# Issuing the small level-score products of a gated linear recurrence between the steps of a dense product

## What was changed

The list of steps is reordered in the second half of the recurrence. M keeps TensorE's four transposes. Its 20 small matmuls are issued inside one dense product for each head, some after each of that product's k steps: I(1,1,0) for head (0,0), F(1,1,2) for (0,1), V(0,2) for (1,0) and KP(0,0,0) for (1,1). DVE's merging becomes a step of its own, MS. GpSimd waits, before it makes the low parts of weight groups 9 and 10, until DVE's level chain of head (1,0) and (1,1) has ended.

```diff
--- before.py
+++ after.py
@@ -81,15 +81,15 @@
     s += [("XN",)] + block_steps(0)
 
     s += [("W", 5), ("L", 0, 0), ("LE", 0, 0), ("LL", 0, 0), ("F", 1, 0, 0), ("FE", 1, 0, 0)] + input_steps(1, 0)
-    s += [("M", 0, 0), ("LA", 0, 1), ("T", 1, 0, 0), ("L", 0, 1), ("I", 1, 1, 0), ("F", 1, 1, 0), ("FE", 1, 1, 0), ("F", 1, 0, 1), ("T", 1, 1, 0), ("FE", 1, 0, 1), ("U", 0, 0)]
-    s += [("LE", 0, 1), ("LL", 0, 1), ("I", 1, 1, 1), ("O", 0, 0), ("S", 1, 0), ("IE", 1, 1), ("F", 1, 1, 1)]
-    s += [("T", 1, 0, 1), ("FE", 1, 1, 1), ("F", 1, 0, 2), ("M", 0, 1), ("T", 1, 1, 1), ("FE", 1, 0, 2), ("F", 1, 1, 2), ("U", 0, 1), ("S", 1, 1)]
-    s += [("T", 1, 0, 2), ("FE", 1, 1, 2), ("O", 0, 1)] + input_steps(1, 2) + [("T", 1, 1, 2)] + block_steps(1)
-
-    s += [("W", 9), ("L", 1, 0), ("LE", 1, 0), ("V", 0, 0), ("LL", 1, 0), ("V", 0, 1), ("V", 0, 2), ("M", 1, 0), ("LA", 1, 1), ("L", 1, 1), ("V", 0, 3), ("U", 1, 0)]
+    s += [("M", 0, 0), ("I", 1, 1, 0), ("MS", 0, 0), ("LA", 0, 1), ("T", 1, 0, 0), ("F", 1, 0, 1), ("L", 0, 1), ("F", 1, 1, 0), ("FE", 1, 1, 0), ("U", 0, 0)]
+    s += [("I", 1, 1, 1), ("T", 1, 1, 0), ("FE", 1, 0, 1), ("LE", 0, 1), ("LL", 0, 1), ("O", 0, 0), ("S", 1, 0), ("IE", 1, 1), ("F", 1, 1, 1)]
+    s += [("T", 1, 0, 1), ("FE", 1, 1, 1), ("F", 1, 0, 2), ("T", 1, 1, 1), ("FE", 1, 0, 2), ("M", 0, 1), ("F", 1, 1, 2), ("MS", 0, 1), ("S", 1, 1)]
+    s += [("T", 1, 0, 2), ("FE", 1, 1, 2), ("U", 0, 1), ("I", 1, 2, 0), ("O", 0, 1), ("I", 1, 2, 1), ("IE", 1, 2), ("T", 1, 1, 2)] + block_steps(1)
+
+    s += [("L", 1, 0), ("LE", 1, 0), ("V", 0, 0), ("LL", 1, 0), ("V", 0, 1), ("W", 9), ("M", 1, 0), ("V", 0, 2), ("MS", 1, 0), ("LA", 1, 1), ("L", 1, 1), ("V", 0, 3), ("U", 1, 0)]
     s += [("LE", 1, 1), ("V", 0, 4), ("O", 1, 0), ("LL", 1, 1), ("V", 0, 5), ("WD", 10), ("W", 10), ("ZA", 0, 0), ("ZA", 0, 1), ("ZE", 0)]
 
-    s += [("WD", 11), ("M", 1, 1), ("KP", 0, 0, 0), ("U", 1, 1), ("KP", 0, 0, 1), ("O", 1, 1), ("RT",), ("K", 0, 0)]
+    s += [("WD", 11), ("M", 1, 1), ("KP", 0, 0, 0), ("MS", 1, 1), ("U", 1, 1), ("KP", 0, 0, 1), ("O", 1, 1), ("RT",), ("K", 0, 0)]
     s += [("W", 11)]
     for hg in range(2):
         g = 10 + 2 * hg
@@ -126,7 +126,11 @@
 LAST_USE.update({8: ("V", 0, 5), 9: ("ZA", 0, 1), 10: ("K", 0, 2), 11: ("QA", 0), 12: ("K", 1, 2), 13: ("QA", 1), 14: ("V", 1, 5), 15: ("ZA", 1, 1)})
 FREE_AFTER = {n + 2: step for n, step in LAST_USE.items()}
 FREE_AFTER.update({18: ("SC", 7), 19: ("SC", 15)})
-F_PAST = [s for s in STEPS if s[0] == "F" and s[3] < PAST]
+F_PAST = [("F",) + s[1:] for s in STEPS if s[0] == "FE"]
+
+
+BESIDE = {("I", 1, 1, 0): (0, 0), ("F", 1, 1, 2): (0, 1), ("V", 0, 2): (1, 0), ("KP", 0, 0, 0): (1, 1)}
+LEVEL_PRODUCTS = 20
 KT_USES = [s for s in STEPS if s[0] in "TM"]
 ROPED = [s for s in STEPS if s[0] in ("K", "QA")]
 VALUED = [s for s in STEPS if s[0] == "V" or s[0] == "ZA" and s[2] == 1]
@@ -502,7 +506,14 @@
                 if k % PIECE == PIECE - 1 and k < KT - 1:
                     last.then_inc(S["w_spent"], 1)
 
-            def product(dst, lhs, rhs, new_group=None, last_use=False):
+            def level_products(step, k, tiles=1, tile=0):
+
+                if step in BESIDE:
+                    first, end = (LEVEL_PRODUCTS * (tile * KT + k + i) // (tiles * KT) for i in range(2))
+                    for i in range(first, end):
+                        level_product(*BESIDE[step], i)
+
+            def product(dst, lhs, rhs, new_group=None, last_use=False, beside=None):
 
                 for k in range(KT):
                     w_wait(new_group, k)
@@ -513,6 +524,8 @@
                     last = nc.tensor.matmul(dst, a_lo, b_hi, start=False, stop=(k == KT - 1))
                     if last_use:
                         spent(last, k)
+                    if beside:
+                        level_products(beside[0], k, *beside[1:])
                 return last
 
             def products(dsts, lhs, rhs, group, last_use=False):
@@ -569,6 +582,7 @@
                             last.then_inc(S["f_mm"], 1)
                     if j == PAST and z == 1:
                         spent(last, k)
+                    level_products(("F", p, z, j), k)
 
             def turn_keys(p, z, j):
                 use = KT_USES.index(("T", p, z, j))
@@ -592,7 +606,7 @@
                     last = products(dsts, lambda i, k: state_tile(j, tiles[i], k), lambda i, k: w(k), 4 * p + 1 if j == 0 else None, j == PAST)
                 else:
                     for i, t in enumerate(tiles):
-                        last = product(dsts[i], lambda k: state_tile(j, t, k), w)
+                        last = product(dsts[i], lambda k: state_tile(j, t, k), w, beside=(("I", p, j, b), 2, i))
                 last.then_inc(S["i_mm"], 1)
 
             def states(p, j):
@@ -635,23 +649,23 @@
                 else:
                     pe.wait_ge(S["u_done"], 4 * KT)
 
-                def tile(ap, c):
-                    return ap[:, c * P:c * P + P]
-
                 for c in range(4):
-                    last = nc.tensor.transpose(bank[4][:, c * P:c * P + P], tile(k_level[128], c), ident[:, :])
+                    last = nc.tensor.transpose(bank[4][:, c * P:c * P + P], k_level[128][:, c * P:c * P + P], ident[:, :])
                 last.then_inc(S["kt_mm"], 1)
+
+            def level_product(p, z, i):
+
                 q_level = {8: q8, 16: q16, 32: q32, 64: q64}
-                for l in range(5):
-                    for c in range(4):
-                        queries_ = slice(c * NEAR, c * NEAR + NEAR)
-                        if l == 0:
-                            last = nc.tensor.matmul(level_out(0)[:, c, :], tile(kbase, c), qbase[:, queries_], start=True, stop=True)
-                        else:
-                            h = LEVELS[l - 1]
-                            dst = level_out(l)[:, c, :].rearrange("p (n h) -> p n h", h=h // 2)
-                            last = nc.tensor.matmul(dst, tile(k_level[h], c), later(q_level[h][:, queries_], h), start=True, stop=True)
-                last.then_inc(S["lev_mm"], 1)
+                l, c = divmod(i, 4)
+                queries_, keys_ = slice(c * NEAR, c * NEAR + NEAR), slice(c * P, c * P + P)
+                if l == 0:
+                    last = nc.tensor.matmul(level_out(0)[:, c, :], kbase[:, keys_], qbase[:, queries_], start=True, stop=True)
+                else:
+                    h = LEVELS[l - 1]
+                    dst = level_out(l)[:, c, :].rearrange("p (n h) -> p n h", h=h // 2)
+                    last = nc.tensor.matmul(dst, k_level[h][:, keys_], later(q_level[h][:, queries_], h), start=True, stop=True)
+                if i == LEVEL_PRODUCTS - 1:
+                    last.then_inc(S["lev_mm"], 1)
 
             def updates(p, z):
                 n = nth("U", p, z)
@@ -689,7 +703,7 @@
                     last = products(dsts, lambda i, k: key_tile(tiles[i], k), lambda i, k: w(k), 8 + 6 * hg)
                 else:
                     for dst, t in zip(dsts, tiles):
-                        last = product(dst, lambda k: key_tile(t, k), w, None, b == PAST + 2)
+                        last = product(dst, lambda k: key_tile(t, k), w, None, b == PAST + 2, (("V", hg, b), len(tiles), t - tiles[0]))
                 last.then_inc(S["v_mm"], 1)
 
             def keys(hg, seg, z):
@@ -706,7 +720,8 @@
                 bk = key_banks(n)[z]
                 wk = w_of(group, slice(P * z, P * z + P))
                 if seg == 0:
-                    last = product(bk.rearrange("p (c a) -> p c a", c=2), wk, lambda k: (xh[:, 0, 0:2, k, :], xl[:, 0, 0:2, k, :]), new)
+                    last = product(bk.rearrange("p (c a) -> p c a", c=2), wk, lambda k: (xh[:, 0, 0:2, k, :], xl[:, 0, 0:2, k, :]), new,
+                                   beside=(("KP", hg, seg, z),))
                 elif seg == 1:
                     product(bk[:, 0:HALF], wk, lambda k: (xh[:, 0, 2, k, :], xl[:, 0, 2, k, :]))
                     last = product(bk[:, HALF:], wk, lambda k: (bh[:, k, 0:HALF], bl[:, k, 0:HALF]))
@@ -1012,6 +1027,9 @@
                 tt(dst, src, half_neg[:, 0:count], ALU.pow).then_inc(S[done], 1)
 
             def w_low(n, *piece):
+                if n in (9, 10):
+
+                    pool.wait_ge(S["lev_ready"], n - 6)
                 for i in piece or range(PIECES):
                     ks_ = slice(PIECE * i, PIECE * i + PIECE)
                     pool.wait_ge(S["w_hi_done"], PIECES * n + i + 1)
@@ -1436,7 +1454,7 @@
                 nc.vector.tensor_scalar(omlb[:, :], lb[:, :], -1.0, 1.0, ALU.mult, ALU.add).then_inc(S["lb_ready"], 1)
 
             dve.wait_ge(S["ident_ready"], 1)
-            walk({"LB": lower_bound, "XA": norms, "X": normed, "FE": forgets, "S": keep_state, "T": keys_low, "IE": inputs_low, "Q": query_gate, "Z": gates, "L": levels, "LE": levels_of_eight, "LL": longer_levels, "M": level_scores,
```

(1 more changed line is left out.)

## The program it belongs to

```python
log_f = jnp.logaddexp(jnp.log(lb), jnp.log1p(-lb) + jax.nn.log_sigmoid(f_logit))
k = -jnp.expm1(log_f)
...
def step(state, inp):
    qc, kc, vc, gc = inp
    b = jnp.cumsum(gc, axis=2)
    o_inter = jnp.einsum('bhck,bhkv->bhcv', qc * jnp.exp(b), state)
    diff = b[:, :, :, None, :] - b[:, :, None, :, :]
    decay = jnp.exp(jnp.where(causal, diff, -jnp.inf))
    scores = jnp.einsum('bhtk,bhtsk,bhsk->bhts', qc, decay, kc)
    o_intra = jnp.einsum('bhts,bhsv->bhtv', scores, vc)
    ...
```

## Baseline

| | |
|---|---|
| time, median of 3 runs | 558.6 us (557.06 to 559.54) |
| the profiled execution: its own time | 555.1 us |
| its span on the slowest core (core 1) | 553.3 us; the other cores 542.4 to 550.2 us |
| PE busy / PE weight load busy | 509.0 us (92%) / 478.1 us (86%) |
| DVE / ACT / GpSimd busy | 289.0 us (52%) / 196.5 us (36%) / 151.7 us (27%) |
| granted TensorE clock, mean: slowest core, die 0, die 1 | 0.965, 0.973, 0.983 |
| chain that ended last | PE 80%, DVE 11%, DMA 3%, ACT 3% |

### One profiled run, no edit

How to read it: one execution, slowest core, us unless ns; L and a number is a source line. 1 busy time by engine, 2 the same in 40 slices (tenths; PEclk the granted TensorE clock), 3 DMA queues, 4 the chain that set the end, 5 groups by cost and what they waited for, 6 DMA issues and landing times.

```text
span 553.3 us, 8790 instructions; the slowest of 8 cores (542.4 to 553.3 us)
## 1 busy us (share of the span) xinstructions
PE 509.0 (92%) x3596; PEld 478.1 (86%) x3596; DVE 289.0 (52%) x587; ACT 196.5 (36%) x364; POOL 151.7 (27%) x146
## 2 busy tenths in 40 slices
PE   0399899999989999999979989999999998999995
PEld 0289799999989988989969988998999988899894
DVE  0758675701783683411294771086552157887613
ACT  4374645432411121222412120032231267666541
POOL 0664040433700000105630040044330302323371
PEclk9999999999988997999997996999999999999998
DMA  8969190036300000003700050355559992200412
GB/s 237 329 204 279 49 280 0 2 77 176 110 1 1 1 1 1 1 26 95 232 11 1 0 153 1 125 158 186 177 153 237 229 235 100 77 1 1 135 57 76
DMA packets 29847, 58.31 MB, mean 105 GB/s; under 512 B 3184, under 2 KB 10992, under 8 KB 29552
## 3 DMA queue, kind: packets, MB, share of 16 engines
q1 hardware_dynamic: 29808, 57.76, 36.0%
HBM read 47.52 MB, written 6.55 MB: 98 GB/s over the span
## 4 chain that ended last, share of the span: by engine, by line
PE 80%; DVE 11%; DMA 3%; ACT 3%; issue 1%; POOL 1%; SPq 0%; DVEq 0%; POOLq 0%; ACTq 0%
PE bank L511 11%; PE bank L512 11%; PE bank L513 11%; PE bank L565 5%; PE bank L566 5%; PE bank L567 5%; PE bank L653 4%; PE bank L757 3%; PE bank L777 3%; PE bank L527 2%; PE bank L526 2%; PE bank L525 2%; DMA xtok<-in_x_tok 2%; PE bank L795 2%; PE bank L608 1%; PE bank L797 1%
## 5 line engine op out<-in xcount | busy, mean ns | idle before, releaser
L1004 POOL TENSOR_TENSOR w_lo<-w_raw,w_hi 128x512 fp32r<-128x512 f32 x80 | 104.3, 1327 | 145.8 <-ACT w_hi L838 145.7
L511 PE MATMUL bank<-w_hi,xh 128*128 128x256 f32 x224 | 65.3, 292 | 4.0 <-DVE v_lo L1086 4.0
L838 ACT CAST w_hi<-w_raw 128x512 fp32r<-128x512 f32 x80 | 47.2, 619 | 51.2 <-DMA w_raw<-in_w_all 50.8
L512 PE MATMUL bank<-w_lo,xh 128*128 128x256 f32 x224 | 64.5, 288 | 0.0
L513 PE MATMUL bank<-w_hi,xl 128*128 128x256 f32 x224 | 64.4, 287 | 0.0
L511 PEld LDWEIGHTS bank<-w_hi,xh 128*128 128x128 f32 x224 | 44.2, 197 | 4.3 <-DVE v_lo L1086 4.2
L512 PEld LDWEIGHTS bank<-w_lo,xh 128*128 128x128 f32 x224 | 44.2, 197 | 0.0
L513 PEld LDWEIGHTS bank<-w_hi,xl 128*128 128x128 f32 x224 | 44.1, 197 | 0.0
L565 PE MATMUL bank<-xh,w_hi 128*128 128x512 f32 x96 | 40.0, 416 | 2.9 <-POOL xl L1004 2.9
L566 PE MATMUL bank<-xl,w_hi 128*128 128x512 f32 x96 | 39.1, 408 | 0.0
L1009 POOL TENSOR_SCALAR ms_o<-ms_o 128x2 f32<-128x2 f32 x4 | 1.8, 446 | 136.1 <-ACT staged L922 136.1
(11 more groups left out here) (217 smaller groups left out, 1447.0 us busy)
## 6 DMA issues: line engine op xcount, KB each, us to landing
w_raw<-in_w_all SPq DMA_DIRECT2D x80, 256.0 KB, 4.9
xtok<-in_x_tok SPq DMA_DIRECT2D x16, 512.0 KB, 9.5
x_raw<-in_x_cols SPq DMA_DIRECT2D x12, 512.0 KB, 11.3
ks<-keys SPq DMA_DIRECT2D x16, 336.0 KB, 10.8
keys<-turned SPq DMA_DIRECT2D x8, 512.0 KB, 4.9
b_raw<-in_x_cols SPq DMA_DIRECT2D x2, 1024.0 KB, 12.9
qd<-turned SPq DMA_DIRECT2D x16, 128.0 KB, 3.8
tab<-in_rope SPq DMA_DIRECT2D x1, 1344.0 KB, 5.9
```

Of the source, the lines that this page charges most:

```text
L511: nc.tensor.matmul(dst, a_hi, b_hi, start=(k == 0), stop=False)
L512: nc.tensor.matmul(dst, a_hi, b_lo, start=False, stop=False)
L838: nc.scalar.copy(w_hi[slot(n)][:, ks_, :], w_raw[slot(n)][:, ks_, :]).then_inc(S["w_hi_done"], 1)
L1004: return nc.gpsimd.tensor_tensor(dst, a, b, op)
```

## Expected

The prediction took TensorE as the bound, slowed by its clock. Terms: -14 clock, -2.5 fourth head's wait, +2 turn-of-keys wait, +1.5 later DVE waits, sum -13 us, giving 545.6 us, between 538 and 557.

## Timing with the edit

The kernel now needs 3.2% more time.

The changed kernel takes 576.9 us (573.3 to 578.8) against 558.0 us for the kernel before in the same session: ratio 1.032, 95% interval 1.0225 to 1.0415. It is slower, not faster.

What follows compares the result with a forecast made beforehand.

Steps and rivals of the forecast that it cites:

- the clock stays up through most of the merged stretches: In the four merged stretches, small products between dense ones keep TensorE's clock up: 12 to 15 us back.
- in the third head the idle time stays near 4 us: Third head: GpSimd relief of about 4 us is spent because the transposes move ahead of one value product.
- the turn of keys of head (1,1), moved ahead of the second head's small products, will wait about 2 us: Second head: with TensorE earlier, the turn of keys waits about 2 us for DVE's forget step ending at 206.6 us.
- holding back GpSimd's low parts removes the fourth head's wait, 2.5 us: Ahead of the fourth head's transposes: DVE's chain ends some 4 us earlier, so the 2.6 us wait goes; term -2.5.
- the small matmuls themselves cost what they cost before at full clock: In the merged products: small passes cost the same as now at full clock, each still loading 128x128 weights.
- The way to the other side: Merged products, thinned by small passes, run wholly at lowered clock; with the new wait about 565 us; slower given 0.08.

## Afterwards

### Why the prediction was wrong

**The main cause.** The new order of the steps makes TensorE wait right ahead of the small products. The clock falls with that idle time, and a merged product, dense matmuls thinned by small ones, often did not bring it back: on the slowest core the clock took 30.3 us where it took 19.4 us before. The forecast was 13 us faster; the kernel became 3.2% slower (1.0225 to 1.0415). Three parts were measured by kernels of their own, on the scale where the kernel before takes 553.8 us:

- GpSimd's two waits alone give 541.9 us (-11.9).
- The new order of the steps on top of them, with the small products not merged, gives 563.5 us (+21.6). On the slowest cores 13.8 us of that is time in which TensorE does nothing (2.0 of them at the kernel's start, where the two do not differ) and 10.6 us is clock.
- Merging on top of that gives 571.5 us (+8.0, between +2.8 and +13.3). Here 1.7 us is time without work and 7.8 us is clock, as the two slowest cores show it.

With 52 dense dummy matmuls in the idle times the same merged kernel took 552.1 us, 19.4 us less, and the clock took 5.0 us in place of 30.3, though TensorE did more work.

**The step that failed: the clock stays up through most of the merged stretches, 12 to 15 us back (a term of -14 us).** The forecast took it that dense work between the small matmuls is enough, named the idle time before the transposes as the exception, and gave it no price. It was enough to hold the clock, and not always to raise it. Where a merged product was entered at the high level with no idle time ahead, it ran at 1.00 on all eight cores and took 9.4 us; with the idle times filled, 31 of 32 ran at 1.00. Behind idle time, 22 of 24 were entered at 0.50 and the other two fell to it within 0.3 us; 10 of the 24 then took 17.5 to 18.2 us, nearly whole at 0.50, with TensorE busy all the while, and 14 came back up within their length (9.9 to 12.6 us). What decides between the two on a given core is not shown. In the kernel before, the small matmuls ran in one run, 4.5 us long at full clock, and the purely dense work behind them brought the clock back. Merging removes that dense stretch. Instead of 14 us given back, the clock took 10.9 us more. Since the time is that of the slowest of eight cores, a drop on some cores is a drop for the kernel.

The Trainium skill (TensorE: Matmul & The Clock Gate, "HAM oscillation — how this bites in real kernels") describes matmul groups that each start cold because a wait ahead of them lets the clock fall. The trace agrees for the entry, with 1.9 and 2.8 us of idle time ahead of a product that ran at 0.50. That section's remedy for a thin product is to restructure the loop so that TensorE stays warm, or to pad it. Here dummy products in the gaps kept it so, for 19.4 us.

**The step "in the third head the idle time stays near 4 us": about right in size, wrong in weight.** It is 3.2 us on the slowest core and up to 4.8 us on others. Its price was taken as zero because it was there before. But before, a whole dense value product of 7.3 us stood between the wait and the small matmuls: the clock fell for 3.4 us inside it and was back at 1.00 when they began. Moving the transposes ahead of that product put the idle time directly ahead of the merged product. With GpSimd's waits and the old order there is almost no idle time there at all (at most 0.6 us on any core), so those 4 us were a gain given away.

**The step that the turn of keys of head (1,1), moved ahead of the second head's small products, will wait about 2 us: right cause, size off by a factor of more than two.** It waited 4.3 us for DVE's forget step, and the transposes behind it 1.4 us more, 5.7 us in all. With the turn put back behind the products this came down to 3.7 us and the second merged product ran at 1.00 everywhere, but the time did not move measurably (ratio to before 1.025, 1.017 to 1.033, beside 1.032 for the whole change), as the first and third products stayed slow on some cores.

**A wait that was missed.** The first merged product stands right behind the first transposes and may not start before DVE has made the low parts of the earlier inputs: 2.8 us, on every core. With the same order of steps and the 20 small matmuls issued in one run behind the transposes, they filled that time and this wait was not there. The forecast took the small matmuls as pure cost; they were also cover. The same at the other end: the masks now wait for a last small matmul at the product's end, and the state update of head (1,1) behind it waits 1.9 us.

**The step that holding back GpSimd's low parts removes the fourth head's wait, 2.5 us: the mechanism right, the term too small.** DVE's last copy went from 1.39 us to 0.28, the wait went, and alone GpSimd's two waits made the kernel 11.9 us faster: 3.8 and 2.6 us of idle time went in the third and fourth head, and clock drops with them. The slowest core's mean clock was 0.978 in place of 0.965 with them, 553.3 x 0.035 - 540.1 x 0.022 = 7.5 us. The Trainium skill (SBUF — State Buffer, "SBUF: two separate sides") calls the port pair that DVE and GpSimd share an exclusive lock held for a whole instruction. The trace agrees: beside GpSimd's subtractions, 1.3 us each, the last three DVE instructions of the chain took 1.39, 1.39 and 1.28 us, where their like take 0.28, 0.28 and 0.22 us.

**The step that the small matmuls themselves cost what they cost before at full clock: nearly right.** With only head (1,1) merged, the product and its small matmuls took 10.2 us at 1.00; 24 dense matmuls at 0.23 us from start to start are 5.5 us of that, which leaves 4.7 us for the 20 small ones, beside 4.5 us in one run. With the idle times filled, merging four heads saved 3.2 us (552.1 against 555.3 us, the latter from two executions).

**The way to the other side** was named: the small passes thin the merged products so much that the clock falls for their whole length, about 565 us. It came true in part. Merged products did run at half clock for their whole length, on the cores that set the time; but they did not pull the clock down, they were entered with it down. This outcome was given too little weight.

**What stays open.** Of the 21.6 us that the new order costs, only the move of the turn of keys was tried by itself; how the rest is shared between the heads is not shown.

### What to carry to other kernels

Before small matmuls are interleaved with a dense product to keep TensorE's clock up, look at what stands right ahead of that product: interleaving holds a high clock but may fail to raise a low one, and it takes away the purely dense stretch that did so here. A run of small matmuls can also be the cover for another engine's work; list what each neighbour waits for before moving it, at its start and at its end. And try the parts of a change one by one: here two semaphore waits on GpSimd were worth 2.1%, and the rest of the change cost 29.6 us, more than twice that.

### What the runs showed of the hardware that was not expected

- The same mixed stream of dense and small matmuls, 9.4 to 9.8 us long at 1.00, ran steadily at 0.50 for 18.2 us on some cores and rose within its length on others, in the same execution.
- Useless dense work in idle times made the kernels faster: 52 matmuls of 128x512 the merged one by 19.4 us, 41 the unmerged one by 8.2 us.
